# The second layer's gate applied where expert rows leave the bank, and a combination of two fused products

## The diff under test

In the second layer VectorE evacuates bank 2, multiplying by the gate, which is held as `G2y` (two half rows, each on 64 partitions); ScalarE no longer copies `Y` there. The combination of that layer is one fused multiply and add into the residual for each gathered row, the second of them in two halves; ScalarE squares by halves. `got[t]` and `got[NX + t]` tell of the two gathers apart. A Sqrt on a spare element follows the units of each layer. The vector loads that stood between the first layer's gathers follow all eight of them, the gate's load is no longer near the end, and the product that forms `A2n` stands in front of the attention scores.

```diff
-        G1n, B2n, A2n, G2n, n2n = (Vb[:, i, :] for i in range(5))
+        G1n, B2n, A2n, n2n = (Vb[:, i, :] for i in range(4))
+        G2y = prod[:, 1, :]
@@ gpsimd, behind the units
-                    pool.dma_start(G2n, row(mod_d[5, 0, D:2 * D], P)).then_inc(fin_in, 16)
                     pool.dma_start(fin_b, row(final_g, P)).then_inc(fin_in, 16)
@@ gpsimd, gathers
-                                                ...).then_inc(got[t], 16)
-                    if l == 0 and t == 1:
-                        for dst, src in [(G1n, ...), (B2n, ...), (A2n, ...), (n2n, norm2_g[1])]:
-                            pool.dma_start(dst, row(src, P)).then_inc(vec1_in, 16)
+                                                ...).then_inc(got[t + l * k * NX], 16)
             moe_rows(0)
+            for dst, src in [(G1n, ...), (B2n, ...), (A2n, ...), (n2n, norm2_g[1])]:
+                pool.dma_start(dst, row(src, P)).then_inc(vec1_in, 16)
+            for h in range(GRP[1]):
+                part = slice(h * TILES[1], (h + 1) * TILES[1])
+                pool.dma_start(G2y[part, :], row(mod_d[5, 0, D + h * HALF:D + (h + 1) * HALF], TILES[1])).then_inc(fin_in, 16)
             moe_rows(1)
@@ scalar, moe_act
-                    if not isinstance(i, int) or i or b:
+                    if l == 0 and (not isinstance(i, int) or i or b):
                         act.wait_ge(d_ps[l], i * XB + b)
...
-                act.wait_ge(d_ps[l], total)
-                nc.scalar.activation(Y_last[:, 0:D // g], bank[2][:, 0:D // g], ACT.Copy).then_inc(y_ready_m[l], 1)
+                if l == 0:
+                    act.wait_ge(d_ps[l], total)
+                    nc.scalar.activation(Y_last[:, 0:D // g], bank[2][:, 0:D // g], ACT.Copy).then_inc(y_ready_m[l], 1)
+                nc.scalar.activation(spare[0:1, 14:15], eps_t[0:1, 0:1], ACT.Sqrt)
@@ scalar, end of the second layer
-            combine_act(1, 0)
             for t in range(NX):
-                if t + 1 < NX:
-                    combine_act(1, t + 1)
-                act.wait_ge(comb_done, NT + t + 1)
-                nc.scalar.activation(comb[2 * t + 1], xr[:, t, :], ACT.Square, accum_out=ssq[:, t:t + 1]).then_inc(ssq_done, 1)
-                act.wait_ge(ssq_done, 2 * NT + t + 1)
-                nc.scalar.activation(rstd[:, t:t + 1], ssq[:, t:t + 1], ACT.Sqrt, bias=eps_t[:, 0:1], scale=1.0 / D).then_inc(sqrt_done, 1)
+                n = NT + NX + t
+                for half in range(2):
+                    cols = slice(half * HALF, (half + 1) * HALF)
+                    act.wait_ge(comb_done, NT + 2 * t + half + 1)
+                    nc.scalar.activation(comb[2 * t + 1][:, cols], xr[:, t, cols], ACT.Square, accum_out=ssq_h[:, half, t:t + 1]).then_inc(ssq2_done, 1)
+                    if half == 0:
+                        act.wait_ge(ssq2_done, 3 * n + 1)
+                        nc.scalar.activation(ssq[:, t:t + 1], ssq_h[:, 0, t:t + 1], ACT.Identity, bias=eps_t[:, 0:1], scale=1.0 / D).then_inc(ssq2_done, 1)
+                act.wait_ge(ssq2_done, 3 * n + 3)
+                nc.scalar.activation(rstd[:, t:t + 1], ssq_h[:, 1, t:t + 1], ACT.Sqrt, bias=ssq[:, t:t + 1], scale=1.0 / D).then_inc(sqrt_done, 1)
@@ vector, moe_dve, end of each unit
                     V_.tensor_copy(HT[l], bank[6][:, 0:F // GRP[l]]).then_inc(ht_ready[l], 1)
+                    if l == 1 and (not isinstance(i, int) or i or b):
+                        dve.wait_ge(d_ps[l], i * XB + b)
+                        ...
+                        V_.tensor_tensor(Y[prev], bank[2][:, :], G2y, ALU.mult).then_inc(y_ready_m[l], 1)
...
+                if l == 1:
+                    dve.wait_ge(d_ps[l], total)
+                    V_.tensor_tensor(Y_last, bank[2][:, :], G2y, ALU.mult).then_inc(y_ready_m[l], 1)
@@ vector, first layer's combination, and ahead of the attention scores
-                if t == NT - 1:
-                    dve.wait_ge(vec1_in, 16 * 4)
-                    step(V_.scalar_tensor_tensor(A2n, A2n, 1.0, n2n, ALU.add, ALU.mult))
...
+            dve.wait_ge(vec1_in, 16 * 4)
+            step(V_.scalar_tensor_tensor(A2n, A2n, 1.0, n2n, ALU.add, ALU.mult))
@@ vector, end of the second layer
+            dve.wait_ge(fin_in, 32)
             moe_dve(1)
-            dve.wait_ge(fin_in, 32)
-            combine(1, 0, NT + 1, G2n)
             for t in range(NX):
-                if t + 1 < NX:
-                    combine(1, t + 1, NT + t + 2, G2n)
+                dve.wait_ge(got[t], 48)
+                step(V_.scalar_tensor_tensor(xr[:, t, :], comb[2 * t], wt[:, 0, t:t + 1], xr[:, t, :], ALU.mult, ALU.add))
+                dve.wait_ge(got[NX + t], 48)
+                for half in range(2):
+                    cols = slice(half * HALF, (half + 1) * HALF)
+                    V_.scalar_tensor_tensor(xr[:, t, cols], comb[2 * t + 1][:, cols], wt[:, 1, t:t + 1], xr[:, t, cols], ALU.mult, ALU.add).then_inc(comb_done, 1)
+            dve.wait_ge(fin_in, 48)
+            for t in range(NX):
                 dve.wait_ge(sqrt_done, 1 + NT + t + 1)
                 step(V_.reciprocal(rstd[:, t:t + 1], rstd[:, t:t + 1]))
                 V_.scalar_tensor_tensor(xr[:, t, :], xr[:, t, :], rstd[:, t:t + 1], fin_b, ALU.mult, ALU.mult).then_inc(out_ready, 1)
```

More of the change, by code:

```diff
@@ L558, in moe_rows @@
                         pool.indirect_dma_start(comb[2 * t + k], None, xs_d[0:ROWS, :],
-                                                bass.IndirectOffsetOnAxis(ap=slot[:, k, t:t + 1].bitcast(mybir.dt.uint32), axis=0)).then_inc(got[t], 16)
-                    if l == 0 and t == 1:
-                        for dst, src in [(G1n, mod_d[4, 0, 0:D]), (B2n, mod_d[4, 0, D:2 * D]), (A2n, mod_d[5, 0, 0:D]),
-                                         (n2n, norm2_g[1])]:
-                            pool.dma_start(dst, row(src, P)).then_inc(vec1_in, 16)
-            moe_rows(0)
+                                                bass.IndirectOffsetOnAxis(ap=slot[:, k, t:t + 1].bitcast(mybir.dt.uint32), axis=0)).then_inc(got[t + l * k * NX], 16)
+            moe_rows(0)
+            for dst, src in [(G1n, mod_d[4, 0, 0:D]), (B2n, mod_d[4, 0, D:2 * D]), (A2n, mod_d[5, 0, 0:D]), (n2n, norm2_g[1])]:
+                pool.dma_start(dst, row(src, P)).then_inc(vec1_in, 16)
+            for h in range(GRP[1]):
+                part = slice(h * TILES[1], (h + 1) * TILES[1])
+                pool.dma_start(G2y[part, :], row(mod_d[5, 0, D + h * HALF:D + (h + 1) * HALF], TILES[1])).then_inc(fin_in, 16)
             moe_rows(1)
@@ L1266, in unit @@
                     V_.tensor_copy(HT[l], bank[6][:, 0:F // GRP[l]]).then_inc(ht_ready[l], 1)
+                    if l == 1 and (not isinstance(i, int) or i or b):
+                        dve.wait_ge(d_ps[l], i * XB + b)
+                        prev, stores = (b - 1) % XB, i if b else i - 1
+                        if not isinstance(stores, int) or stores > 0:
+                            dve.wait_ge(y_out[l][prev], stores * (16 * GRP[l]))
+                        V_.tensor_tensor(Y[prev], bank[2][:, :], G2y, ALU.mult).then_inc(y_ready_m[l], 1)
                 x_copy(0, 0)
@@ L1271, in moe_dve @@
                 x_copy(0, 1)
-                units(dve, l, unit)
+                total = units(dve, l, unit)
+                if l == 1:
+                    dve.wait_ge(d_ps[l], total)
+                    V_.tensor_tensor(Y_last, bank[2][:, :], G2y, ALU.mult).then_inc(y_ready_m[l], 1)
             def combine(l, t, n, G2):
```

## The computation

```python
def _grouped_moe(h, router_w, router_b, w_gate, w_up, w_down):
    gates = _route(h, router_w, router_b)          # two nonzero weights per token
    y = 0
    for e in range(16):
        act = silu(h @ w_gate[e]) * (h @ w_up[e])
        y = y + gates[:, e:e + 1] * (act @ w_down[e])
    return y

# layer 0: x and ctx;  layer 1: x alone
x = x + g1 * y_mixer
h2 = rmsnorm(x, norm2_g) * (1 + sc2) + sh2
x = x + g2 * _grouped_moe(h2, ...)
return rmsnorm(x, final_g)
```

## Where the time went without the edit

| what | value |
| --- | --- |
| median of 3 runs | 1111.12 us (1110.02 to 1112.59) |
| the profiled execution's own time | 1113.88 us |
| its span | 1112.3 us |
| mean granted TensorE clock | 0.906 |
| busy: PE, DVE, ACT, POOL | 81%, 35%, 22%, 19% |
| chain that ended last: PE, DMA, DVE, ACT | 57%, 27%, 5%, 3% |
| largest entry of the chain by line | the DMA of `in_moe_w_up`, 22% |

### Profiler output for the unedited kernel

How to read it: one execution, slowest core, us unless ns; L and a number is a source line. 1 busy time by engine, 2 the same in 40 slices (tenths; PEclk the granted TensorE clock), 3 DMA queues, 4 the chain that set the end, 5 groups by cost and what they waited for, 6 DMA issues and landing times.

```text
span 1112.3 us, 11046 instructions
## 1 busy us (share of the span) xinstructions
PE 901.8 (81%) x3878; PEld 366.0 (33%) x3879; DVE 384.2 (35%) x798; ACT 239.9 (22%) x455; POOL 214.2 (19%) x271
## 2 busy tenths in 40 slices
PE   3999999699328899999997199898639999778780
PEld 2543433244102233333332044564313333222220
DVE  1197878546401111111111334782421111111113
ACT  3154444512200000000000331683201000000002
POOL 0176767400120011111101300000020111110011
PEclk9799999799658999999999599999759999998995
DMA  9989766991765999668999704503556889999954
GB/s 366 353 343 398 303 264 235 414 413 66 318 258 222 422 417 422 236 243 353 400 421 426 252 0 171 227 2 151 231 203 246 321 354 417 423 420 422 422 215 160
DMA packets 58493, 331.72 MB, mean 298 GB/s; under 512 B 5535, under 2 KB 13775, under 8 KB 29646
## 3 DMA queue, kind: packets, MB, share of 16 engines
q1 hardware_dynamic: 42272, 278.41, 62.1%
q0 software_dynamic: 15664, 52.18, 12.4%
q10 hardware_dynamic: 510, 0.51, 0.1%
HBM read 304.26 MB, written 26.90 MB: 298 GB/s over the span
## 4 chain that ended last, share of the span: by engine, by line
PE 57%; DMA 27%; DVE 5%; issue 3%; ACT 3%; POOL 2%; SPq 1%; POOLq 0%; ACTq 0%; DVEq 0%
DMA W<-in_moe_w_up 22%; PE bank L891 15%; PE bank L815 10%; PE bank L852 8%; PE bank L903 7%; PE bank L983 5%; PE bank L831 2%; PE bank L760 2%; DMA W<-in_w_mod 2%; PE bank L1015 2%; PE bank L1032 2%; POOL P L488 1%; DMA W<-xs_d,slot 1%; DMA P<-xs_d 1%; ACT W L725 1%
## 5 line engine op out<-in xcount | busy, mean ns | idle before, releaser
L891 PE MATMUL bank<-W,P 128*64 128x512 f32 x1280 | 307.1, 636 | 44.8 <-DMA W<-in_moe_w_up 31.1
L891 PEld LDWEIGHTS bank<-W,P 128*64 128x64 f32 x1280 | 95.0, 145 | 228.1 <-issue 223.0
L1250 DVE COPY P<-bank 128x512 f32<-128x512 f32 x42 | 29.1, 692 | 357.7 <-PE bank L760 357.7
L903 PE MATMUL bank<-W,P 128*64 128x512 f32 x640 | 146.1, 598 | 1.1 <-DVE P L1266 1.1
L527 POOL DMA_DIRECT2D xs_d<-E x76 | 40.7, 537 | 461.3 <-ACT E L671 445.1
L815 PE MATMUL bank<-W 128*128 128x512 f32 x256 | 114.7, 608 | 1.6 <-DVE W L1089 1.6
L488 POOL TENSOR_TENSOR P<-P,prod 128x512 f32<-128x512 f32 x80 | 101.9, 1273 | 52.5 <-ACT prod L616 41.7
L1124 DVE SCALAR_TENSOR_TENSOR bank<-vpad,par,bank 128x512 f32<-128x512 f32 x144 | 96.1, 748 | 0.0
L852 PE MATMUL bank<-W,P 128*128 128x512 f32 x192 | 85.9, 610 | 6.6 <-ACT P L632 5.9
L760 PE MATMUL bank<-small,P 128*128 128x128 f32 x248 | 48.7, 307 | 46.9 <-DVE P L1256 43.5
L665 ACT ACTIVATE P<-bank 128x256 f32<-128x256 f32 x40 | 15.4, 384 | 325.1 <-PE bank L891 325.1
(11 more groups left out here) (225 smaller groups left out, 703.4 us busy)
## 6 DMA issues: line engine op xcount, KB each, us to landing
W<-in_moe_w_gate SPq DMA_DIRECT2D x32, 2048.0 KB, 11.0
W<-in_moe_w_up SPq DMA_DIRECT2D x32, 2048.0 KB, 15.5
W<-in_moe_w_down SPq DMA_DIRECT2D x32, 2048.0 KB, 14.0
W<-in_w_mod SPq DMA_DIRECT2D x16, 2048.0 KB, 11.7
W<-in_w_mod SPq DMA_DIRECT2D x12, 1024.0 KB, 16.0
P<-xs_d POOLq DMA_DIRECT2D x44, 256.0 KB, 7.1
xs_d<-E POOLq DMA_DIRECT2D x76, 128.0 KB, 6.1
xs_d<-prod POOLq DMA_DIRECT2D x1, 8704.0 KB, 44.1
```

Of the source, the lines that this page charges most:

```text
L891: last = nc.tensor.matmul(bank[0][TILES[l] * h:TILES[l] * (h + 1), 0:2 * F // g].rearrange("p (u f) -> p u f", u=2), xt[:, j, q, :], gu_w[ ...
L903: last = nc.tensor.matmul(bank[2][TILES[l] * h:TILES[l] * (h + 1), 0:D // g], ht[:, j, q, :], d_w[slot][:, n * q + j, h * D // g:(h + 1) * ...
L1250: V_.tensor_copy(XT[l].rearrange("p (j q t) -> p j q t", j=n, q=g), bank[4][:, 0:D // g].rearrange("p (j t q) -> p j q t", j=n, q=g)).then ...
```

## Expected

The prediction took the second layer's experts as bound by matmuls, then the weight stream, with only the chain after the last weights able to move the end much. Sum: -4.2 + 0.8 - 0.3 = -3.7 us, 1111.12 to 1107.4, range 1105.2 to 1109.8.

## Measured

Change in run time: -0.49%.

| | before | changed |
| --- | --- | --- |
| median of 9 runs | 1112.14 us (1106.43 to 1117.13) | 1106.32 us (1103.71 to 1108.90) |
| ratio of the two | | 0.9951, 95% interval 0.9930 to 0.9972 |
| the profiled execution's own time | 1113.88 us | 1103.71 us |
| its span | 1112.3 us | 1102.1 us |
| mean granted TensorE clock | 0.906 | 0.916 |

The kernel is faster by 0.5%, with 0.3 to 0.7% in the interval. The two profiled executions lie 10.2 us apart, more than the medians' 5.8, so only part of that belongs to the change. Cut at events that both traces have, the spans compare like this. A stretch ends where the next one begins.

What follows compares the result with a forecast made beforehand.

Steps and rivals of the forecast that it cites:

- The sum's largest term: Second layer's combination, behind the last gather: VectorE's operations take about 4.4 us instead of 8.56, a gain of 4.2 us.
- ScalarE's half Square and root: Second layer's combination: half Square, accumulator read and Sqrt hide beneath tile 0's final product; the whole Square takes only 1.06.
- The cost of VectorE's evacuation: Second layer's last unit: down product starts 0.7 us later, last evacuation is 0.1 us longer; cost 0.8 us.
- The strongest way to the other side: Serial evacuation delays TensorE in every second-layer unit: 12.6 us for some 18 units, giving 1119; no separate chance given.
- The root's table loaded ahead: First layer's combination: the earlier root table brings nothing, since the reciprocal follows VectorE's combination directly.
- 0.3 together: First layer's tile 1 gather freed of vector loads (at most 0.5) and absent gate load at the end: 0.3 us gained.
- The A2n product in front of the attention scores: Before attention: the product fits in VectorE's wait there; no term in the sum.

## Afterwards

### Why the prediction was right, and which terms it mis-sized

The main cause is the second layer's combination behind the last gathers. From the moment at which tile 1's last gathered row was taken up (by ScalarE before, by VectorE now), the final product ended after 8.56 us before and after 4.29 us now: 4.27 us of a difference of 5.8 between the medians (1112.14 and 1106.32 us). Three variants of the changed kernel that keep this combination repeat it, with 4.30, 4.30 and 4.28 us. With the combination put back to unfused operations on whole tiles, the gate still in the rows, that step took 6.75 us and the kernel 1108.57 us. So 1.81 us came from the two gate products that left this place, and 2.46 from the order of the work: VectorE starts on a row as soon as its own gather lands, ScalarE's scaling is folded in, and the mean square is taken by halves beneath VectorE's work. These three were not measured apart.

Point by point:

- The sum's largest term, 4.2 us gained in the combination because VectorE's own operations (two halves, two reciprocals, two final products) set its length, about 4.4 us: measured 4.27 gained and 4.29 long. Right in size and in mechanism, though the two halves took 1.42 us together and not 1.28, and the handovers less than was allowed for them. The gather was taken to stay at 5.23 us; the one on the path took 5.68, and tile 1's first product ended only just as the last gather landed. ScalarE's half Square and root did finish beneath tile 0's final product: its root was done at 1097.50, when VectorE was still in the product until 1097.53.
- The cost of VectorE's evacuation, 0.8 us, only in the last unit: measured 0.72 us, of which 0.64 lie between the last gate and up product and the last down product (5.18 before, 5.82 after) and 0.08 between the start of the last evacuation and its stores (1.38, 1.46). With ScalarE evacuating again (and the gate left out) both steps went back, to 5.16 and 1.37 us.
- The strongest way to the other side, such a cost in every unit, 1119 us: it did not occur. The units in which TensorE sets the pace stayed 11.6 us apart in either form, and the stretch from the second layer's first gate product to its last took 237.70 us with VectorE evacuating and 237.41 with ScalarE put back. The bank is next written seven microseconds of gate and up product later. Only the last unit has no such product in front of its down product.
- The root's table loaded ahead brings nothing in the first layer: right, the reciprocal stood behind VectorE's combination before and after, and with the vector loads put back and the table still loaded ahead the step took 9.48 us, no less than the 9.29 of the kernel before. The Trainium skill ("ScalarE: Activation LUTs", section "What ACT_TABLE_LOAD costs") gives 1283 ns for the load itself and about 1380 ns for a drain with it. The load's rows show 1.28 us in every trace, so the first figure agrees. In the kernel before, the root began 0.01 us behind the load's end in the second layer (1103.67 + 1.28, then 1104.96); no row shows a drain there. Neither this table load nor the first layer's lay on the chain of the kernel before.
- The step that missed is the term of "0.3 together" for the vector loads and the absent gate load. It measured 2.0 us: the vector loads behind the gathers brought 0.61 us in the first layer (from tile 0's rows in hand to its reciprocal 9.29 before, 8.68 after, and 9.48 with the loads put back), and the absent gate load 1.42 us (5.34 to 3.92 us from the last stores' issue to the first gather). The prediction gave the store's landing no number, and that was the step which the load had lengthened: 3.86 us in the chain before, 2.46 after. With the load put back alone, the step from the stores to the first gather was 5.14 us again and the kernel took 1108.16 us; three variants without the load had 3.92 to 4.06 us.
- The A2n product in front of the attention scores costs nothing: VectorE waited 3.28 us for TensorE before them, and still waits 2.02 us for it with the product in front.

Why the gate's load mattered: together with the final norm's load of the same size, which stayed, it stood in the transfer queue in front of the last expert rows, 512 KB ahead of 256 KB in two stores which the gathers need in memory. The load alone lengthened the wait by 1.22 us. That is less than its bytes take at the rate of that moment: with the load put back, the transfers ran at 299 GB/s between 1084.4 and 1088.0 us, at which 512 KB take 1.75 us. The load is issued 2.3 us ahead of the stores, so part of it may have moved before they queued; no run separates that.

Of the sum, -4.27 + 0.72 - 1.42 - 0.61, the traces give -5.6 us, and 0.4 us more lie in the last gate and up product (8.78 to 8.58 us, granted clock 0.81 and 0.82) and the gathers (9.79 to 9.59, and 9.49 to 10.21 in the variants), which nothing here ties to the change. The forecast was a gain of 3.7 us. The gain by the medians was 5.8, and 1.7 of the 2.1 us between them are the mis-sized term. The time itself, 1106.32 us, lies only 1.1 below the forecast of 1107.4, because the kernel before moved by 1.0 us between its two sets of runs (medians 1111.12 and 1112.14): that closeness is in part luck.

### What to carry to other kernels

Behind the last transfer of a kernel count every operation between the landing and the end, and ask which of them could run on what lands earlier: here order and fusing were worth 2.46 us, moving the multiplication away 1.81. An operation moved to an engine that seems idle is paid where no other work covers the handover, in this kernel once, in the last unit. Look also at what stands in the queue in front of the last store: a 512 KB load in front of it cost 1.2 us here. Whether that load alone could be moved elsewhere in the kernel before, without the rest of the change, was not tried.

### What the runs showed of the hardware

- The profiled executions of the changed kernel and its four variants had spans from 1101.1 to 1111.4 us, while their medians lie between 1105.99 and 1108.57 us. The attention stretch took 123.78 and 124.35 us at a granted clock of 0.98, 124.90 and 124.99 at 0.97, and 127.02 and 127.20 at 0.95, with the same matmuls. A difference of 10 us between two profiles was therefore no measure of the change.
- The last gate and up product of 32 matmuls took 8.78 us at a granted clock of 0.81 in the kernel before and 7.09 us at 1.00 in the kernel where ScalarE evacuated, behind idle times of 3.80 and 2.12 us; the matmuls of the down product behind it took 3.65 us for 16 in both. The idle time before it does not settle what decided on the lower clock: in the first layer of another execution 32 matmuls took 8.78 us at 0.81 behind an idle time of 2.25 us.
- A 512 KB load in the queue ahead of two stores of 128 KB lengthened the time from the stores' issue to the gather that waits for them from between 3.92 and 4.06 us (four kernels) to 5.14 and 5.34 us (two kernels).
